# One decode-and-prefill step of a hybrid decoder trunk: the V-row gathers of the PEER layers no longer wait for TensorE's unit counter

### What is the reference?

```python
def peer(x, w_q, subkeys, u, v):
    ...
    def block(args):
        xb, ib, gb = args
        ub = jnp.take(u, ib, axis=0)
        a = jax.nn.gelu(jnp.einsum('td,ted->te', xb, ub), approximate=False)
        vb = jnp.take(v, ib, axis=0)
        return jnp.einsum('te,ted->td', a * gb, vb)
```

### Which lines change?

The wait on `units_used` stays for the 96 gathers of U rows (`q < STEPS`, where `STEPS` is 96) and goes for the 96 gathers of V rows. These still wait for their row buffer. Both layers run the same code.

```diff
                     elif q >= STEPS + BUFFERS:
                         pool.wait_ge(sem("row_added"), STEPS * L + q - STEPS - BUFFERS + 1)
-                    pool.wait_ge(units_used, u0 + pace(q))
+                    if q < STEPS:
+                        pool.wait_ge(units_used, u0 + pace(q))
                     table, pick, k = (io["u_rows"], pick_u, q) if q < STEPS else (v_table, pick_v, q - STEPS)
```

### Where does the old version spend its time?

How to read it: one execution, slowest core, us unless ns; L and a number is a source line. 1 busy time by engine, 2 the same in 40 slices (tenths; PEclk the granted TensorE clock), 3 DMA queues, 4 the chain that set the end, 5 groups by cost and what they waited for, 6 DMA issues and landing times.

```text
span 2031.1 us, 36343 instructions
## 1 busy us (share of the span) xinstructions
PE 1960.4 (97%) x13324; PEld 1783.0 (88%) x13324; DVE 1132.1 (56%) x2628; ACT 601.9 (30%) x1267; POOL 1134.2 (56%) x840
## 2 busy tenths in 40 slices
PE   9999999999999999999999998999999999999997
PEld 8965456798999999989999887989999999999997
DVE  5425564427997588144444443269984881444443
ACT  6634443252244444400000251522444444000001
POOL 6811111172899999933333360728999999433330
PEclk9999999999999999999999998999999999999999
DMA  7549998646999989999999733469999999999994
GB/s 265 181 157 363 352 355 341 229 163 188 363 362 360 339 317 316 349 406 398 389 382 398 260 114 114 167 185 352 363 363 346 318 316 344 401 395 390 376 395 173
DMA packets 163624, 626.70 MB, mean 309 GB/s; under 512 B 19869, under 2 KB 20613, under 8 KB 154041
## 3 DMA queue, kind: packets, MB, share of 16 engines
q1 hardware_dynamic: 92712, 335.37, 44.7%
q0 software_dynamic: 70288, 288.00, 38.6%
q10 hardware_dynamic: 512, 1.87, 0.3%
HBM read 582.85 MB, written 42.30 MB: 308 GB/s over the span
## 4 chain that ended last, share of the span: by engine, by line
PE 79%; DMA 13%; DVE 3%; issue 2%; ACT 2%; POOL 1%; SPq 0%; POOLq 0%; ACTq 0%; DVEq 0%
PE pa L434 43%; PE pa L645 23%; DMA raw<-in_units 13%; PE pb L434 12%; POOL split L1842 1%; DVE big L1648 1%; ACT big L1305 0%; DVE big L1386 0%; DVE top L1384 0%; DVE xl L1398 0%; POOL split L1850 0%; DVE halves L1648 0%; DVE big L1767 0%; DVE big L1763 0%; PE pb L761 0%
## 5 line engine op out<-in xcount | busy, mean ns | idle before, releaser
L434 PE MATMUL pa<-big,raw 128*128 128x168 f32 (+1 forms) x4736 | 756.1, 320 | 20.1 <-DMA raw<-in_units 17.1
L434 PEld LDWEIGHTS pa<-big,raw 128*128 128x128 f32 x4736 | 709.0, 191 | 56.5 <-issue 13.8
L645 PE MATMUL pa<-big,raw 128*128 (+1 forms) x4096 | 611.1, 309 | 13.2 <-DMA raw<-in_units 11.9
L645 PEld LDWEIGHTS pa<-big,raw 128*128 128x128 f32 x4096 | 585.3, 190 | 36.1 <-issue 32.6
L1570 DVE SCALAR_TENSOR_TENSOR scb<-big,scb 128x1024 f32<-128x1024 f32 x120 | 154.8, 1290 | 193.0 <-DMA big<-in_units,big 193.0
L1922 POOL DMA_INDIRECT big<-in_units,big x126 | 138.9, 1103 | 203.5 <-PE pa L645 117.7
L434 PE MATMUL pa<-xh,split 128*128 128x264 f32 x1184 | 219.3, 285 | 4.2 <-POOL split L1842 2.4
L1021 ACT CAST split<-raw 128x512 fp32r<-128x512 f32 x152 | 87.5, 617 | 411.2 <-DMA raw<-in_units 339.5
L1842 POOL TENSOR_TENSOR split<-raw,split 128x512 fp32r<-128x512 f32 x128 | 163.4, 1299 | 51.6 <-ACT split L1021 51.5
L434 PEld LDWEIGHTS pa<-xh,split 128*128 128x128 f32 x1184 | 183.7, 188 | 7.9 <-issue 4.9
L1930 POOL TENSOR_TENSOR big<-big,x_rows_sb 128x1024 f32<-128x1024 f32 x80 | 189.6, 2370 | 1.5
(11 more groups left out here) (288 smaller groups left out, 2081.4 us busy)
## 6 DMA issues: line engine op xcount, KB each, us to landing
raw<-in_units SPq DMA_DIRECT2D x636, 512.0 KB, 6.2
big<-in_state_in POOLq DMA_DIRECT2D x20, 1024.0 KB, 9.5
out_state_out<-big POOLq DMA_DIRECT2D x20, 1024.0 KB, 9.8
halves<-in_state_in POOLq DMA_DIRECT2D x12, 1024.0 KB, 8.5
out_state_out<-halves POOLq DMA_DIRECT2D x12, 1024.0 KB, 11.5
out_c_prompt<-big POOLq DMA_DIRECT2D x4, 1024.0 KB, 7.3
x_rows_sb<-x_rows POOLq DMA_DIRECT2D x8, 512.0 KB, 11.6
big<-in_skeys POOLq DMA_DIRECT2D x2, 1024.0 KB, 6.9
```

The lines of the kernel that those rows point to most:

```text
L434: return pe.matmul(out, lhs, rhs, start=start, stop=stop)
L645: ins = pe.matmul(y_bank(c), ring[:, i % RING, c * P:(c + 1) * P], row, start=first and c % 2 == 0, stop=last, skip_group_check=True)
```

### How long did it take before?

| what | value |
|---|---|
| time, median of 3 | 2032.41 us |
| the profiled execution's own time | 2033.2 us |
| its span | 2031.1 us |
| TensorE matmul busy | 1960.4 us (97%) |
| VectorE busy | 1132.1 us (56%) |
| GpSimd busy | 1134.2 us (56%) |
| DMA queue of the units (q1) | 335.37 MB, 44.7% of the 16 engines' span |
| DMA queue of the gathers (q0) | 288.00 MB, 38.6% |
| chain that ended last | PE 79%, DMA `raw<-in_units` 13% |

### Did it help?

Change in run time: +0.83%.

The changed kernel takes 2048.26 us (median of three, 2045.38 to 2052.43) against 2032.41 us: the medians are 15.8 us apart. The ratio is 1.0083, with a 95% interval of 1.0053 to 1.0114, that is 11 to 23 us slower. The profiled executions agree: spans of 2046.5 us after and 2031.1 us before, 15.4 us apart.

The account below looks back on a forecast made before the run. TensorE (2.31 us a unit alone) and the DMA engines were taken as close to their limits; 2 to 3 us lost a layer, 5 to 6 us in two, gave 2038 us, range 2027 to 2053.

Parts of the forecast that it names:

- The wait that goes is real, and the gathers become bound by the DMA: GpSimd stands 84.8 us before V gathers for TensorE's units; without the pace DMA, no more the counter, bounds the gathers.
- Units and gathers get half each: At 1738 to 1768 us, gathers behind the pace: DMA moves 410 GB/s, units get 205 GB/s, 2.55 us each.
- The gathers end about 25 us earlier: In one layer's paced stretch, 75 gathers take 192 us instead of 217, ending near 1960 instead of 1985 us.
- A unit takes 2.56 us beside unpaced gathers: While gathers run, TensorE gets 75 units in 192 us, 11 short of 86; 2 to 3 us a layer lost.
- The forecast's own sum: One layer: 11 missing units take 25 us at 2.31 us, plus a 1.69 us fold: 1987 to 1988, not 1985 us.
- One fold more in the tail: After the gathers end, a fold of 1.69 us comes on top of the missing units' 25 us.
- The strongest way to the other side: Pace leaves DMA at 390 against 410 GB/s; units keeping 2.50 us save 2 to 3 us a layer, about 2027 us.

### Why was the prediction right in its direction and too small in its size?

The forecast was 2038 us, 5 to 6 us over the kernel before, in a range of 2027 to 2053 us. The kernel took 2048.26 us, 15.8 us more than before.

A unit is 512 KB of V that TensorE multiplies by, 128 of them in a layer's down-projection. A V gather brings 512 KB of picked rows, 96 in a layer. A fold is the 1.69 us in which TensorE adds 16 gathered tokens' parts into the output, six in a layer.

**The main cause.** The change makes the kernel 15.8 us slower because the V gathers, no longer held back by TensorE's unit counter, fill the DMA early. In the second layer the gathers' and the units' queues split 409 GB/s about evenly for 227 us (46.99 and 45.73 MB), and a unit takes 2.62 us, folds included, instead of 2.54 us. All rows have landed 28 to 30 us earlier in a down-projection than with the wait, which nothing needs. 24 units instead of 8 or 9 are then left for a stretch in which TensorE runs at its own 2.28 us a unit and the DMA is 58% busy. The two down-projections grow by 7.0 and 8.1 us, 15.2 of the 15.4 us by which the profiled spans differ. Some 13 us of that arise beside the V gathers and after them; 2 to 3 us were lost in the second layer before paced and unpaced gathers part, and what made those was not found. With V gathers of a quarter of the bytes, issued unpaced all the same, the down-projections took 302.7 and 304.3 us, which is TensorE's own pace plus the folds, so it is the bytes and not the way of issuing them. With the wait kept but its last target moved from unit 246 to 235, the kernel took 2041.2 us, 11 us over the runs of the kernel before taken with it (2029.75 us), so it isn't the missing wait as such either.

The split has a rule in the Trainium skill: "DMA: Bandwidth & Descriptors", section "Queues, rings and completion order", says that each DMA engine goes round-robin between the queue rows that have work for it, a packet at a time. The trace agrees: 46.99 against 45.73 MB, although 8.1 gathers and only 2.8 unit loads were in flight on average.

Point by point:

- *The wait that goes is real, and the gathers become bound by the DMA.* Right. 84.8 us of waiting for the counter in the second layer went, and the DMA moved 409 GB/s while the gathers ran, where it had moved 393.
- *Units and gathers get half each, as in the 30 us of the old trace in which the gathers ran behind their pace.* Right to 3% (0.201 MB per us for the units, 0.207 for the gathers).
- *The gathers end about 25 us earlier, and nothing at the end waits for them.* Right. The last row landed at 272 us into the stretch, on the mean of both layers, instead of at 300 us.
- *A unit takes 2.56 us beside unpaced gathers, so 2 to 3 us are lost in a layer.* This is the term that was mis-sized. It was taken from 30 us without a fold (11.75 units) and set against a paced rate of 2.53 us that had folds in it. Over the whole stretch the unit took 2.62 us. In 227 us that is 86.5 units instead of 88.7, so about two units more are left, 5 us at 2.28 us each. The forecast's own sum (the units that are missing when the gathers end, at TensorE's pace, plus a fold, less the time by which the gathers end earlier) gives 7.7 us in the first layer and 5.5 us in the second with the measured rates and ends (in the second, 14.7 units at 2.28 us and a fold of 1.69 us, less 29.7 us), and 2.4 and 0.2 us with 2.56 us a unit. Measured were 7.0 and 8.1 us; the rest is the first 45 us of each stretch, with 0.7 us won in the first layer and the 2.6 us lost in the second. With seven eighths of every fold left out, the unit took 2.59 us instead of 2.62 us. So about half of the missing 0.06 us are folds that the wait for the DMA does not fully hide; for the other half no run shows the cause.
- *One fold more in the tail.* Right in kind: of six folds, two instead of one came after the last row or with the last units. But folds play no part in the difference: with seven eighths of each left out, the changed kernel and the kernel before stayed 15.9 us apart in the down-projections.
- *The strongest way to the other side: the pace leaves DMA time unused, and the units could gain from a fuller DMA.* The DMA did get fuller, by 16 GB/s, and all of it and more went to the gathers. The units' own rate fell by 7 GB/s.

What stays open: pacing only the last half of the gathers brought the down-projections back to 644.1 us (642.2 us before), but the kernel took 2 to 8 us more than the kernel before. The trace of that one execution accounts for about 2 us of the 4.9 us between the medians. The rest may be no more than the choice of executions: the profiled one of the kernel before took 2033.2 us, 3.4 us over the median of the runs taken beside this kernel, so differences of 2 or 3 us between two traces are not firm. A pace that ends later than unit 246 was not tried.

### What carries over to other kernels?

When two streams share a saturated DMA and only one of them feeds the engine that sets the end, hold the other back so that it ends only shortly before the critical one (here with 8 units left instead of 23): issued as early as buffers allowed, it took half of the bytes here, and what the critical stream lost couldn't be made up once its engine ran at its own pace. To judge such a change, compare the rate of the critical stream over the whole contended stretch, with the same things inside it on both sides, and count the units that are left when the other stream ends. Read the critical engine's idle time under "issue" too: here it grew by 15.7 us, about the whole loss, and the wait that names the DMA didn't grow. A wait that vanishes from an engine off the critical path (here 85 us on GpSimd) says nothing of time won.

### What did the runs show of the hardware?

- The depth of a queue did not set its share while both had work. With 8.1 V gathers and 2.8 unit loads in flight, the gathers moved 46.99 MB and the units 45.73 MB. A gather landed after 23.6 or 25.2 us in the middle case (by buffer area) instead of 8.2 or 7.7 us with 3.4 in flight, while a unit load went from 6.9 to 7.4 us only.
- Work taken from TensorE where units wait for the DMA shortened the kernel in part. With seven eighths of every fold left out (17.8 us of work in 12 folds), the two down-projections became 12.4 us shorter with unpaced gathers and 13.2 us with paced ones.
- With V gathers of a quarter of the bytes, the stretch between the two down-projections took 538.8 us instead of the changed kernel's 547.5 us, though no gather of V runs there. In the other six traces it took 543.3 to 549.3 us, so about half of the 8.7 us lies within that spread. TensorE's granted clock (1.00 is 2.4 GHz, the upper of its two levels; a mean below that mixes both) was higher there, though in the 50 us after the first down-projection TensorE had been busy alike (46.7 us in both, at 1.00). Windows of all instructions from 50 us after the last matmul of the first down-projection (us; busy PE, PEld, DVE, ACT, POOL; PEclk, DMA share, GB/s), in the changed kernel:

```profile
1200.00:1300.00 100.00, 89.51 (x557) 76.91 (x557) 43.08 (x102) 35.19 (x102) 28.71 (x24) 0.91 0.31 106
```

  and with a quarter of the bytes:

```profile
1173.10:1273.10 100.00, 89.48 (x603) 77.88 (x602) 43.17 (x103) 38.63 (x110) 33.27 (x27) 0.98 0.34 117
```

  In the other six traces the clock of this window was 0.91 to 0.95, and the length of the stretch didn't follow it (549.3 us at 0.95, 543.3 us at 0.93). The activations differ with the gathered rows. Whether the clock, the data or something else made the 8.7 us was not tried.
